# Expert routing in a hybrid encoder layer: the first eight experts of a pair from a table of 64 sums, the first expert without a table, and a later place for the next pair's routing

**Profiler page.** One profiled execution on the slowest core, in us unless ns is written; L12 is line 12 of the kernel. 1 busy time (PEld: TensorE's weight loads), 2 busy tenths in 40 slices (PEclk: granted clock), 3 DMA queues, 4 the chain that ended last, 5 costly groups with the idle time before them and its releaser, 6 DMA issues.

```text
span 314.1 us, 3201 instructions; the slowest of 8 cores (308.4 to 314.1 us)
## 1 busy us (share of the span) xinstructions
PE 213.5 (68%) x1169; PEld 118.2 (38%) x1169; DVE 172.3 (55%) x444; ACT 51.8 (17%) x147; POOL 86.3 (27%) x87
## 2 busy tenths in 40 slices
PE   8699999999897387645705644623645656567862
PEld 8388448586754233212202212201212222224541
DVE  2583000740374398864698754598854555555543
ACT  1443000660120331100211100012100000000020
POOL 0101200400006203864212844220844332315000
PEclk9679999999999655985556967555975555555887
DMA  7999999970854999999999999999999999999941
GB/s 199 306 346 323 365 313 330 322 276 0 231 173 141 288 327 324 311 327 321 341 343 334 339 334 344 329 343 336 339 311 328 340 337 333 338 332 335 331 156 33
DMA packets 12135, 92.49 MB, mean 294 GB/s; under 512 B 1364, under 2 KB 1492, under 8 KB 2776
## 3 DMA queue, kind: packets, MB, share of 16 engines
q0 software_dynamic: 9504, 67.11, 63.9%
q1 hardware_dynamic: 2388, 24.82, 24.5%
q10 hardware_dynamic: 228, 0.36, 0.4%
HBM read 92.03 MB, written 0.26 MB: 294 GB/s over the span
## 4 chain that ended last, share of the span: by engine, by line
PE 32%; DMA 31%; DVE 17%; POOL 7%; issue 7%; another core or an unknown queue 3%; ACT 1%; POOLq 1%; DVEq 0%
DMA w_place<-in_experts,expert 31%; POOL w_place L1088 7%; PE psum L405 7%; PE psum L627 6%; PE psum L412 6%; PE psum L542 2%; PE psum L418 2%; PE psum L454 2%; DVE o_place L921 1%; PE psum L395 1%; PE psum L586 1%; DVE o_place L944 1%; DVE o_place L946 1%; DVE key_of L947 1%
## 5 line engine op out<-in xcount | busy, mean ns | idle before, releaser
L627 PE MATMUL psum<-w_place,diag 128*64 128x256 f32 x512 | 102.6, 545 | 80.5 <-DVE diag L996 76.6
L1088 POOL DMA_INDIRECT w_place<-in_experts,expert x66 | 78.4, 1188 | 148.8 <-PE psum L627 106.8
L986 DVE SCALAR_TENSOR_TENSOR o_place<-w_place,x 128x1024 f32<-128x1024 f32 x64 | 78.2, 1223 | 44.8 <-DMA w_place<-in_experts,expert 44.7
L627 PEld LDWEIGHTS psum<-w_place,diag 128*64 128x64 f32 x512 | 42.2, 186 | 138.6 <-DVE diag L996 114.7
L743 ACT ACTIVATE active<-hidden 128x1 f32<-128x1 f32 x64 | 13.0, 203 | 151.9 <-DVE o_place L986 150.4
L996 DVE TENSOR_SCALAR diag<-ident,active,gate 128x64 f32<-128x64 f32 x64 | 27.9, 435 | 17.5 <-ACT active L743 16.9
L405 PE MATMUL psum<-w_place,x_place 128*128 128x256 f32 (+1 forms) x80 | 21.2, 423 | 0.0
L412 PE MATMUL psum<-x_place,w_place 128*128 128x128 f32 (+1 forms) x80 | 19.7, 403 | 0.0
L405 PEld LDWEIGHTS psum<-w_place,x_place 128*128 128x128 f32 x80 | 16.0, 205 | 4.1 <-issue 0.2
L586 PE MATMUL psum<-q_place,o_place 128*64 128x256 f32 x128 | 14.3, 380 | 0.4 <-ACT o_place L655 0.4
L412 PEld LDWEIGHTS psum<-x_place,w_place 128*128 128x128 f32 x80 | 11.4, 191 | 7.3 <-issue 7.3
(11 more groups left out here) (153 smaller groups left out, 180.5 us busy)
## 6 DMA issues: line engine op xcount, KB each, us to landing
q_place<-in_wq SPq DMA_DIRECT2D x4, 2048.0 KB, 47.2
o_place<-in_w_out SPq DMA_DIRECT2D x1, 4096.0 KB, 45.2
w_place<-in_w_in SPq DMA_DIRECT2D x1, 3072.0 KB, 25.2
w_place<-in_w_in SPq DMA_DIRECT2D x2, 1536.0 KB, 31.6
q_place<-in_x_rolled SPq DMA_DIRECT2D x4, 512.0 KB, 9.0
w_place<-in_w_in SPq DMA_DIRECT2D x2, 1024.0 KB, 13.0
w_place<-in_experts,expert POOLq DMA_INDIRECT x66, 20.3
x_place<-in_keys SPq DMA_DIRECT2D x1, 1024.0 KB, 6.0
```

What stands on the lines that cost most here:

```text
L627: last = nc.tensor.matmul(y_halves[CHUNK * half:CHUNK * (half + 1), i, :], diag[:, s % DIAGS, :], ring[:, s % RING, at:at + 256], start=Fa ...
L986: nc.vector.scalar_tensor_tensor(out=products[:, s % 2, :], in0=ring[:, s % RING, 0:D], scalar=1.0, in1=x1[:, :], op0=ALU.mult, op1=ALU.mu ...
L1088: return nc.gpsimd.indirect_dma_start(out=out, out_offset=None, in_=experts, element_offset=first, in_offset=bass.IndirectOffsetOnAxis(ap= ...
```

**Timings so far.**

| | us |
|---|---|
| median of 3 runs | 315.8 |
| the profiled execution's span, slowest core (core 3) | 314.1 |
| spans of the 8 cores | 308.4 to 314.1 |
| TensorE busy | 213.5 (68%) |
| VectorE busy | 172.3 (55%) |
| GpSimd busy | 86.3 (27%) |
| gathers' packets, share of 16 DMA engines | 63.9%, 67.11 MB |

**Reference program.**

```python
def peer_ffn(x, w_q, sub_keys, expert_u, expert_v):      # 8 heads, 128 keys a half, top 16
    q = (xt @ w_q).reshape(n_tok, PEER_HEADS, 2, D_SUBKEY)
    sc = jnp.einsum('thzd,hznd->thzn', q, sub_keys)
    top_v, top_i = lax.top_k(sc, PEER_TOPK)
    cand_s = top_v[:, :, 0, :, None] + top_v[:, :, 1, None, :]
    cand_i = top_i[:, :, 0, :, None] * N_KEYS + top_i[:, :, 1, None, :]
    best_s, pos = lax.top_k(cand_s, PEER_TOPK)           # over the 256 sums
    e_idx = jnp.take_along_axis(cand_i, pos, axis=-1)
    gate = jax.nn.softmax(best_s, axis=-1)
    # for each token: sum over its 128 experts of gate * gelu(x . expert_u[e]) * expert_v[e]
x = layer_norm(ALPHA * x + ffn, ln2_g[l], ln2_b[l])
```

**Modification.**

- The first eight experts of a pair come from the 8x8 table of the sums of the first eight maxima of each half; the next eight come from the 16x16 table, in which the eight found are replaced.
- For pair 0, expert 0 is the sum of the two largest scores and needs no table; GpSimd waits for it alone, then for experts 1 to 7, then for each further eight.
- Pair 1 is no longer routed ahead of the first step; the next pair is routed behind step 4 of a pair, and ScalarE's order of Gelus and exponentials follows that.
- The two broadcasts of the last norm's rows move ahead of the queries of pairs 1 to 3.

```diff
--- before.py
+++ after.py
@@ -84,7 +84,12 @@
...
-ROUTING = (("q", 0), ("qT", 0), ("sc", 0), ("x1", 0), ("x1", 1), ("q", 1), ("q", 2), ("q", 3), ("qT", 1), ("sc", 1), ("qT", 2), ("sc", 2),
+AHEAD = 4
+HALF_K = TOPK // 2
...
+ROUTING = (("q", 0), ("qT", 0), ("sc", 0), ("x1", 0), ("x1", 1), ("ln2", 0), ("ln2", 1), ("q", 1), ("q", 2), ("q", 3), ("qT", 1), ("sc", 1), ("qT", 2), ("sc", 2),
            ("qT", 3), ("sc", 3))
...
@@ -108,7 +113,6 @@
...
     jobs.extend([((what, hp), "dve" if what == "sc" else "act") for what, hp in ROUTING])
-    jobs.extend([(("ln2", i), "act") for i in range(2)])
     return jobs
...
@@ -188,6 +192,8 @@
...
         hot = in_o_place(2 * TOPK * TOPK)
+        small = in_o_place(HALF_K * HALF_K)
+        small_left = in_o_place(HALF_K * HALF_K)
...
@@ -605,13 +611,14 @@
...
+            def ln2_rows(i):
+                ps = open_job(("ln2", i))
+                pe.wait_ge(rows_ln2_loaded, 16)
+                close(nc.tensor.matmul(ps, spread_ln2[:, LN2_AT["halves"]], spread_ln2[:, LN2_AT[("ln2_g", "ln2_b")[i]]],
+                                       start=True, stop=True))
...
             for what, hp in ROUTING:
-                {"q": queries, "qT": transposed_queries, "sc": key_scores, "x1": whole_rows}[what](hp)
...
-            pe.wait_ge(rows_ln2_loaded, 16)
-            for i, vector in enumerate(("ln2_g", "ln2_b")):
-                close(nc.tensor.matmul(open_job(("ln2", i)), spread_ln2[:, LN2_AT["halves"]], spread_ln2[:, LN2_AT[vector]],
-                                       start=True, stop=True))
+                {"q": queries, "qT": transposed_queries, "sc": key_scores, "x1": whole_rows, "ln2": ln2_rows}[what](hp)
...
@@ -737,8 +744,8 @@
...
-            def gelus(hp):
-                for s in range(hp * TOPK, (hp + 1) * TOPK):
+            def gelus(hp, ks):
+                for s in range(hp * TOPK + ks.start, hp * TOPK + ks.stop):
                     act.wait_ge(dot_done, s + 1)
...
@@ -746,21 +753,25 @@
...
                 evac(("x1", half), x1[:, half * 512:(half + 1) * 512], bank(("x1", half)))
-            for hp in range(1, PAIRS):
-                queries(hp)
+            for i in range(2):
+                evac(("ln2", i), ln2_sb[:, i, :], bank(("ln2", i)))
+            queries(1)
+            gate_exponentials(0)
+            queries(2)
+            gelus(0, slice(0, 2))
+            queries(3)
+            gelus(0, slice(2, 3))
             transposed_queries(1)
-            gate_exponentials(0)
+            gelus(0, slice(3, 4))
             transposed_queries(2)
             transposed_queries(3)
-            for i in range(2):
-                evac(("ln2", i), ln2_sb[:, i, :], bank(("ln2", i)))
             gate_exponentials(1)
-            gelus(0)
-            gate_exponentials(2)
-            gelus(1)
-            gate_exponentials(3)
-            gelus(2)
-            gelus(3)
+            gelus(0, slice(AHEAD, TOPK))
+            for hp in range(1, PAIRS - 1):
+                gelus(hp, slice(0, AHEAD))
+                gate_exponentials(hp + 1)
+                gelus(hp, slice(AHEAD, TOPK))
+            gelus(PAIRS - 1, slice(0, TOPK))
             ln_std(LN_2)
...
@@ -911,66 +922,80 @@
...
-            def first_eight(rows):
...
-                for values, _, scores, _ in rows:
-                    last = nc.vector.max(values[:, 0:8], scores)
-                link(last)
-                for values, indices, scores, scratch in rows:
-                    nc.vector.max_index(indices[:, 0:8], values[:, 0:8], scores)
-                    last = nc.vector.match_replace(scratch, values[:, 0:8], scores, LOWEST)
-                return last
...
-            def next_eight(rows):
-                for values, _, _, scratch in rows:
-                    last = nc.vector.max(values[:, 8:16], scratch)
-                link(last)
-                for values, indices, _, scratch in rows:
-                    last = nc.vector.max_index(indices[:, 8:16], values[:, 8:16], scratch)
-                link(last)
...
             experts_found = [0]
...
-            def experts_at(hp, ks):
...
-                n = ks.stop - ks.start
-                nc.vector.tensor_scalar(pos_u[:, 0, ks], pos[:, hp, ks], 4, None, ALU.logical_shift_right)
-                link(nc.vector.tensor_scalar(pos_u[:, 1, ks], pos[:, hp, ks], 15, None, ALU.bitwise_and))
-                link(nc.vector.tensor_copy(pos_f[:, :, ks], pos_u[:, :, ks]))
-                shape = [P, 2, n, TOPK]
-                hot4 = hot[:, 0:2 * n * TOPK].rearrange("p (z k a) -> p z k a", z=2, k=n)
-                hot3 = hot[:, 0:2 * n * TOPK].rearrange("p (s a) -> p s a", a=TOPK)
-                link(nc.vector.tensor_tensor(hot4, pos_f[:, :, ks].unsqueeze(3).to_broadcast(shape),
-                                             iota.unsqueeze(1).unsqueeze(1).to_broadcast(shape), ALU.is_equal))
-                link(nc.vector.tensor_tensor(hot4, hot4, top_f[:, :, :].unsqueeze(2).to_broadcast(shape), ALU.mult))
-                link(nc.vector.tensor_reduce(key_of[:, 0:2 * n], hot3, AX.X, ALU.add))
-                nc.vector.scalar_tensor_tensor(out=expert[:, hp * TOPK + ks.start:hp * TOPK + ks.stop],
-                                               in0=key_of[:, 0:n], scalar=float(NKEYS), in1=key_of[:, n:2 * n],
-                                               op0=ALU.mult, op1=ALU.add).then_inc(expert_ready, 1)
+            def expert_is_known(ins):
+                ins.then_inc(expert_ready, 1)
                 experts_found[0] += 1
...
+            def experts_at(hp, ks, wide):
...
+                n, bits = ks.stop - ks.start, wide.bit_length() - 1
+                nc.vector.tensor_scalar(pos_u[:, 0, ks], pos[:, hp, ks], bits, None, ALU.logical_shift_right)
+                link(nc.vector.tensor_scalar(pos_u[:, 1, ks], pos[:, hp, ks], wide - 1, None, ALU.bitwise_and))
+                link(nc.vector.tensor_copy(pos_f[:, :, ks], pos_u[:, :, ks]))
+                shape = [P, 2, n, wide]
+                hot4 = hot[:, 0:2 * n * wide].rearrange("p (z k a) -> p z k a", z=2, k=n)
+                hot3 = hot[:, 0:2 * n * wide].rearrange("p (s a) -> p s a", a=wide)
+                link(nc.vector.tensor_tensor(hot4, pos_f[:, :, ks].unsqueeze(3).to_broadcast(shape),
+                                             iota[:, 0:wide].unsqueeze(1).unsqueeze(1).to_broadcast(shape), ALU.is_equal))
+                link(nc.vector.tensor_tensor(hot4, hot4, top_f[:, :, 0:wide].unsqueeze(2).to_broadcast(shape), ALU.mult))
+                link(nc.vector.tensor_reduce(key_of[:, 0:2 * n], hot3, AX.X, ALU.add))
+                expert_is_known(nc.vector.scalar_tensor_tensor(
+                    out=expert[:, hp * TOPK + ks.start:hp * TOPK + ks.stop], in0=key_of[:, 0:n], scalar=float(NKEYS),
+                    in1=key_of[:, n:2 * n], op0=ALU.mult, op1=ALU.add))
...
+            def sums_of(hp, a, b):
...
+                shape = [P, a.stop - a.start, b.stop - b.start]
+                return (top_v[:, hp, 0, a].unsqueeze(2).to_broadcast(shape),
+                        top_v[:, hp, 1, b].unsqueeze(1).to_broadcast(shape))
...
             def route(hp):
+                low, high = slice(0, HALF_K), slice(HALF_K, TOPK)
                 produced(dve, ("sc", hp))
-                rows = [(top_v[:, hp, z, :], top_i[:, hp, z, :], bank(("sc", hp))[:, z * NKEYS:(z + 1) * NKEYS],
-                         work[:, z * NKEYS:(z + 1) * NKEYS]) for z in range(2)]
-                evac_done(first_eight(rows))
+                scores = [bank(("sc", hp))[:, z * NKEYS:(z + 1) * NKEYS] for z in range(2)]
+                left = [work[:, z * NKEYS:(z + 1) * NKEYS] for z in range(2)]
+                for z in range(2):
+                    last = nc.vector.max(top_v[:, hp, z, low], scores[z])
+                link(last)
+                for z in range(2):
+                    last = nc.vector.max_index(top_i[:, hp, z, low], top_v[:, hp, z, low], scores[z])
+                link(last)
+                if hp == 0:
+                    expert_is_known(nc.vector.scalar_tensor_tensor(
+                        out=expert[:, 0:1], in0=top_i[:, 0, 0, 0:1], scalar=float(NKEYS), in1=top_i[:, 0, 1, 0:1],
+                        op0=ALU.mult, op1=ALU.add))
+                nc.vector.tensor_copy(top_f[:, :, low], top_i[:, hp, :, low])
+                link(nc.vector.tensor_tensor(small.rearrange("p (a b) -> p a b", a=HALF_K), *sums_of(hp, low, low),
+                                             ALU.add))
+                link(nc.vector.max(best[:, hp, low], small))
+                link(nc.vector.max_index(pos[:, hp, low], best[:, hp, low], small))
+                experts_at(hp, slice(1 if hp == 0 else 0, HALF_K), HALF_K)
...
+                for z in range(2):
+                    last = nc.vector.match_replace(left[z], top_v[:, hp, z, low], scores[z], LOWEST)
+                evac_done(last)
                 evacuated(dve, ("sc", hp))
-                next_eight(rows)
...
```

(52 more changed lines are left out.)

**After the run.** The kernel now needs 1.1% less time.

The changed kernel takes 310.69 us (median of 4 runs, 310.48 to 314.71) where the kernel before takes 315.27 us (314.03 to 316.48, 4 runs). The ratio is 0.9887, 95% interval 0.9844 to 0.9931: 1.1% faster, about 3.6 us. The medians alone differ by 4.6 us; the ratio also weighs the changed kernel's execution of 314.71 us. The profiled execution's span went from 314.1 to 308.9 us; core 3 is the slowest core in both, and in the kernel before it stood out: its other cores took 308.4 to 310.8 us.

What follows compares the result with a forecast made beforehand. The prediction took the stream of 67 MB of gathered rows to bound the kernel from first gather to last step. Its start 5.5 us earlier, with the ring not draining, gave 310.6 us, range 308.3 to 314.2.

Steps and rivals of the forecast that it cites:

- the ring: Eight slots for gathered rows: step 0 ends at about 115 us, eight gathers last to about 119, so no draining.
- The bound: From first expert gather to last step the 67 MB gather stream binds; the end moves with its start unless slots empty.
- The size of the earlier start: Between key scores and first gather: expert 0 known at 89.6 instead of about 95.1 us, stream starting 5.5 us earlier.
- Gather 0 was to bridge the gap: At the stream's start: gather 0, over 3 us long, covers 92.8 to 95.2 us, when data of experts 1 to 7 can flow.
- 3.2 us from index to data: At the first gather: experts known at about 95.1 us, data flowing from about 98.3, some 3.2 us.
- the way to a slower kernel: Gelus 0 to 3 on ScalarE delay later scores and step 0 until after 125 us: 317.5 us; slower has chance 0.05.
- the last norm's rows only move 2 us of TensorE's work: The final norm's rows, made earlier, only move 2 us of PE work.
- a later route of pair 1 is harmless: Behind step 4 a route costs some 10 us of VectorE while about four gathers, 12 us, are queued: no draining.
- The time itself: Whole kernel: 310.6 us, range 308.3 to 314.2; chances faster 0.84, same 0.11, slower 0.05.

**Why the prediction was right on the time and wrong on the ring.**

**The cause of the gain.** From the first gather to the tail the kernel is bound by a stream of 67 MB of gathered rows, and the time changes by the idle time of the DMA engines at its beginning. The change cut that idle time, between 92 and 142 us, from 5.8 to 2.5 us a core; the time fell from 312.24 to 308.89 us where the change was measured again, on another chip. With only the first gather held back, to 7.6 us after the key scores, the kernel took 1.0050 times the time of before: the early start carries the gain.

**The bound: right.** The forecast was that the end moves with the start of the gather stream, unless the eight ring slots run empty. Both halves hold. In the six kernels timed beside the kernel before, the change itself among them, what was lost or won is what the DMA engines idled more or less between 92 and 142 us, within 0.4 us (within 1.0 us when counted from 84 us on, with one trace of each kernel).

**The size of the earlier start: right.** The forecast was 5.5 us, from the operations left out between the key scores and the first expert. The first gather went from 7.15 to 1.65 us after the first maxima of the scores, 5.5 us. Experts 1 to 7 were put 3.8 us after those maxima and came 4.1 us after them (90.43 plus 0.17, less 86.47). Gather 0 was to bridge the gap until their rows flow; it nearly did, with 0.8 us idle up to 112 us.
The Trainium skill, in "DMA: Bandwidth & Descriptors", section "Latency and other measured facts", puts the first byte of a DMA issued by GpSimd at about 1 us, the emission of its descriptors. The trace agrees on the emission: the first gather's instruction takes 1.17 us and the next ones 0.94 us; the first data show later than that figure, 1.7 to 2.9 us after the instruction's start over the cores of the changed kernel and 1.7 to 3.0 us in the kernel before. The forecast's 3.2 us from index to data, read on one core, is the upper end of this.

**That the ring would not drain: wrong.** Step 0 was put at 115 us and the end of the first eight gathers at 119 us, with no gap. In the trace the ninth gather goes out at 114.2 to 118.1 us, and where the stream ran empty new data follow 1.6 to 2.8 us later, which the forecast left out of the comparison; the data of the first eight end there at 117.5 to 119.3 us. The DMA share at 118 to 122 us fell to 0.47 to 0.67 on four cores, and the idle time after 112 us rose from 0.5 to 1.6 us. The chain behind step 0 was not followed in the forecast: ScalarE's evacuations of queries stand behind Gelus that wait for dot products, the scores of all pairs stand behind these, and TensorE's first step behind all scores. On cores 4 to 7 of the changed kernel two or three of the first four dot products waited for gathered rows, 0.3 to 2.0 us each; on cores 0 to 3 none did, and there the first Gelu came late, behind an evacuation that started only at 101.5 to 101.8 us. With Gelus 0 to 3 alone moved behind the evacuations the ninth gather went out at 109.7 to 115.3 us, where the change itself, on the same chip, had 114.6 to 119.5 us. The chain was named as the way to a slower kernel, and by itself it is one: with the old tables in the new places, the kernel took 1.0037 times the time of before, and the ninth gather went out at 120.5 to 124.2 us instead of 116.3 to 122.6.

TensorE's clock, too, was not in that sum. Cores 0 to 3 of the changed kernel began the scores of pair 1 within 0.4 us of each other (107.3 to 107.7 us) and had the same work from there to the first freed slot. On core 1 the granted clock stayed at 1.00 (2.4 GHz) up to 118 us, and the ninth gather followed 6.9 us later; on cores 0, 2 and 3, where TensorE had waited 2.7 to 3.1 us for the evacuation, it was 0.50 (1.2 GHz) from 108 to 116 us, and the ninth gather followed 10.4 to 10.5 us later. Of these four, core 1 alone had no empty stretch. The windows of core 0 and, behind it, of core 1 (third column from the right: the mean granted clock; next: the DMA share):

```profile
102.00:118.00 16.00, 11.84 (x73) 7.13 (x71) 12.58 (x53) 6.23 (x14) 0.00 (x0) 0.68 0.99 324
118.00:122.00 4.00, 3.05 (x30) 1.65 (x26) 3.63 (x8) 0.41 (x2) 3.31 (x3) 1.00 0.66 152
```

```profile
102.00:118.00 16.00, 10.38 (x95) 6.68 (x91) 12.92 (x54) 6.11 (x13) 2.96 (x4) 1.00 0.99 317
118.00:122.00 4.00, 1.54 (x8) 0.77 (x8) 3.39 (x8) 0.41 (x2) 0.79 (x1) 0.80 1.01 381
```

When the change was measured again it was core 3 that had 1.00 and 6.9 us, and cores 0 to 2 that had 0.50 and 10.5 us. No run changed the clock by itself, and why one core kept the higher level is open.

**That the last norm's rows only move 2 us of TensorE's work: mis-sized.** With these rows alone put back behind the scores the kernel took 1.0058 times the time of before, where the whole change takes 0.9882. Their products and evacuations lie between the last scores and step 0 there, at a granted clock of 0.50: the two products took 3.78 us, against 1.98 us at 1.00 in the changed kernel, and from their start to TensorE's next work, which needs their evacuation, it was 4.5 us on every core. The ninth gather went out at 119.5 to 123.1 us, on average 4.2 to 4.6 us later against the scores than in the two traces of the whole change, and the DMA engines idled 6.7 us after 112 us. The kernel before, core 2, shows the same stretch:

```profile
107.98 3.78 PE L613 MATMUL psum<-x_place 2*128 2x512 f32 x4
...
112.44 1.98 PE L621 MATMUL psum<-o_place,alpha_ident 64*64 64x256 f32 x8 [0.69 <-ACT o_place L655]
```

**That a later route of pair 1 is harmless: right, and short of the point.** The route took VectorE 9.6 us on core 3, where some 10 us were forecast, and the stream stayed full behind it. But its place is a condition of the gain. With the new tables, but pair 1 routed ahead of the first step, the kernel took 1.0015 times the time of before: the stream began early, ran nearly empty at 118 to 126 us on the slowest core and gave all of it back (4.8 us idle after 112 us against 1.6). And its place has little room: with Gelus 0 to 3 moved behind the evacuations, step 0 ended earlier and the stretch at 118 to 122 us was full, but the route then stood ahead of dot product 4 until 128 us, the stream ran short at 130 to 138 us on the slowest core, and the ratio was 0.9917 (0.9885 to 0.9949) against 0.9882 (0.9852 to 0.9911).

**The time itself: closer than the sum deserved.** Forecast were 310.6 us, 5.2 us below the 315.8 us known then; measured were 310.69 us. But the ratio says 1.1%, or 3.6 us, and the medians of the second measurement 3.35 us: the earlier start of 5.5 us less 0.8 us of gaps up to 112 us and 1.1 us more idle time behind it, both put at nothing in the sum. That the absolute number came out to 0.1 us is luck: the kernel before was taken at 315.8 us, and its four executions spread from 314.03 to 316.48 us.

**What to carry to other kernels.**

Where a ring of gathered rows bounds a stretch, look at two times: when the first gather goes out, and when the first slot comes free. An earlier start pays only as far as the first slot comes free, and the refill's data arrive, before the gathers in flight are used up (here eight of them: on one core data flowed from 90 us, and the DMA engines ran empty at 118 us); beyond that each microsecond won at the start is lost again at the first refill. So a change can need all of its parts (this one showed nothing or a loss with any one of them left out), and what stands ahead of the first consumer (here two small broadcasts) can be worth as much as the earlier start.

**What the runs showed of the hardware that was not expected.**

The gathers move at a lower rate behind a start of the stream, while the DMA engines read as fully busy: 268 GB/s at a share of 0.98 at 98 to 102 us, against 334 GB/s at 0.99 from 138 to 290 us (changed kernel, core 3). It is not a matter of the first eight alone: at 108 to 112 us the rate had reached 334 GB/s, and behind the short empty stretch it was down again, 272 GB/s at 1.01 from 126 to 130 us, where the kernel with the moved Gelus, whose stream had not paused until then, had 332 GB/s at 1.01. Why is open.

In the changed kernel ScalarE's evacuation of the queries of pair 2 starts 3 us later on core 3 than on core 4, and for a reason that the trace does not name. The timelines of core 3 and, behind it, of core 4:

```profile
101.46 0.39 ACT L662 ACTIVATE o_place<-psum 128x256 f32<-128x256 f32 x1 [6.42 <-remote]
```

```profile
98.31 0.39 ACT L662 ACTIVATE o_place<-psum 128x256 f32<-128x256 f32 x1 [1.45 <-PE psum L592]
```

Cores 0 to 3 show this wait (101.5 to 101.8 us), cores 4 to 7 wait for TensorE alone (98.3 to 99.1 us); the first weighting of a step falls at 103.5 to 103.8 and 100.3 to 101.1 us. When the change was measured again cores 0 to 3 showed such waits too, and with the last norm's rows put back cores 4 to 7. So it is not tied to one die; no run told its cause.
